# Output projection and FFN of a finished query block, issued between the attention steps of the next block

**Profile.** The page is one execution under the profiler, slowest core; times in us unless marked ns, Lnnn a source line. Parts: engine busy times, 40 slices in busy tenths (PEclk is TensorE's granted clock), DMA queues, the critical chain, the costliest instruction groups (busy, mean ns, idle before and its releaser), DMA issues. The chain is left out here.

```text
span 2639.3 us, 48150 instructions; the slowest of 8 cores (2625.7 to 2639.3 us)
## 1 busy us (share of the span) xinstructions
PE 2373.8 (90%) x16914; PEld 1234.7 (47%) x17046; DVE 1119.2 (42%) x1595; ACT 1608.6 (61%) x2038; POOL 102.4 (4%) x124
## 2 busy tenths in 40 slices
PE   7988884888888888888888878999999999999998
PEld 3433432555555555555555543444444444444444
DVE  4887873444443435444344442323232323232322
ACT  3888887999998999999999961212121212122221
POOL 1212120000000000000000000000000000000000
PEclk9999997999999999999999998999999999999999
DMA  8445346121334221111111027353435353535241
GB/s 173 132 125 160 114 107 194 40 43 34 60 65 89 62 67 28 41 45 37 41 41 41 19 64 224 88 152 88 152 88 153 87 152 88 153 87 163 80 132 64
DMA packets 251341, 249.13 MB, mean 94 GB/s; under 512 B 10340, under 2 KB 209636, under 8 KB 249608
## 3 DMA queue, kind: packets, MB, share of 16 engines
q1 hardware_dynamic: 243944, 220.72, 28.9%
q0 software_dynamic: 7072, 25.17, 6.1%
q10 hardware_dynamic: 96, 0.16, 0.0%
HBM read 220.83 MB, written 69.75 MB: 110 GB/s over the span
## 5 line engine op out<-in xcount | busy, mean ns | idle before, releaser
L732 ACT ACTIVATE sb_PT<-ps_s,sb_farb 128x1024 bf16<-128x1024 f32 x840 | 857.8, 1152 | 26.6 <-PE ps_s L676 26.2
L691 PE MATMUL ps_o<-sb_Vt,sb_PT 128*128 128x129 bf16 x8192 | 655.7, 222 | 25.1 <-DVE sb_oo L775 12.1
L691 PEld LDWEIGHTS ps_o<-sb_Vt,sb_PT 128*128 128x128 bf16 x8192 | 472.3, 98 | 264.9 <-issue 260.4
L676 PE MATMUL ps_s<-sb_qT,sb_kT 64*128 64x512 bf16 x2048 | 404.7, 384 | 109.3 <-ACT sb_P L727 39.5
L1024 ACT ACTIVATE sb_sg<-ps_pg 128x512 f32<-128x512 f32 x176 | 105.1, 597 | 474.4 <-PE ps_pg L954 474.3
L1078 DVE TENSOR_TENSOR sb_actT<-ps_pu,sb_sg 128x512 bf16<-128x512 f32 x176 | 121.7, 692 | 478.7 <-PE ps_pu L962 472.7
L973 PE MATMUL ps_po<-sb_wd,sb_actT 128*128 128x512 bf16 x1377 | 307.8, 379 | 1.6
L765 DVE TENSOR_TENSOR sb_PT<-sb_P,sb_strip 128x1024 bf16<-128x1024 f32 x184 | 218.2, 1222 | 189.7 <-ACT sb_P L727 183.1
L1000 ACT ACTIVATE sb_sg<-sb_hblk 128x1024 f32<-128x1024 f32 x64 | 67.6, 1057 | 343.9 <-DVE sb_hblk L1035 343.9
L312 PE MATMUL ps_pj<-sb_nT,sb_w_in 128*128 128x512 bf16 x1001 | 250.7, 387 | 21.2 <-ACT sb_Vt L384 12.9
L676 PEld LDWEIGHTS ps_s<-sb_qT,sb_kT 64*128 64x128 bf16 x2048 | 123.7, 93 | 252.1 <-issue 222.3
(11 more groups left out here) (107 smaller groups left out, 1793.4 us busy)
## 6 DMA issues: line engine op xcount, KB each, us to landing
sb_wg<-w_gate_b SPq DMA_DIRECT2D x88, 512.0 KB, 4.2
sb_wu<-w_up_b SPq DMA_DIRECT2D x88, 512.0 KB, 5.6
sb_xt<-x SPq DMA_DIRECT2D x32, 512.0 KB, 5.1
sb_hblk<-x SPq DMA_DIRECT2D x32, 512.0 KB, 7.7
out<-sb_hblk SPq DMA_DIRECT2D x32, 512.0 KB, 2.7
sb_A<-a_s SPq DMA_DIRECT2D x32, 256.0 KB, 2.7
sb_U<-u_s SPq DMA_DIRECT2D x32, 256.0 KB, 3.2
sb_H<-h_s SPq DMA_DIRECT2D x32, 256.0 KB, 3.6
```

The lines of the kernel that those rows point to most:

```text
L676: m = pe.matmul(k.ps_s[g % NSL][:, w, :], lhsT=k.kT[rows, h, kt * P:(kt + 1) * P], rhs=k.qT[rows, h, qb * TB:(qb + 1) * TB], start=True, s ...
L691: m = pe.matmul(out_region(k, r), lhsT=k.PT[g % NPT][:, w, s * P:(s + 1) * P], rhs=k.Vt[:, kt, h, 0:129], start=(kt == 0 and r % 3 == 0), ...
L732: act.activation(out=k.PT[g % NPT][:], in_=k.ps_s[g % NSL][:], func=AF.Exp, bias=k.farb[:, h, side:side + 1]).then_inc(k.s_p, 1)
```

**Timings so far.**

| what | value |
|---|---|
| time, median of 3 runs (lowest to highest) | 2797.91 us (2653.2 to 2865.25) |
| the profiled execution | 2640.73 us |
| span of its slowest core, which the profile shows | 2639.3 us |
| granted TensorE clock of that core, mean | 0.981 |
| busy: PE, ACT, DVE, POOL | 2373.8, 1608.6, 1119.2, 102.4 us |

**Reference program.**

```python
s1 = jnp.einsum('bhqd,bhkd->bhqk', q1_blk, k1).astype(jnp.float32) * scale + bias
s2 = jnp.einsum('bhqd,bhkd->bhqk', q2_blk, k2).astype(jnp.float32) * scale + bias
attn = jax.nn.softmax(s1, axis=-1) - lam * jax.nn.softmax(s2, axis=-1)
return jnp.einsum('bhqk,bhkd->bhqd', attn.astype(v.dtype), v)
...
mixed = jnp.concatenate([y_attn, y_lru], axis=-1)
h = h + jnp.einsum('bse,ed->bsd', mixed, w_out[l])
n2 = rms_norm(h, ffn_norm_g[l])
g = jnp.einsum('bsd,df->bsf', n2, w_gate[l])
up = jnp.einsum('bsd,df->bsf', n2, w_up[l])
h = h + jnp.einsum('bsf,fd->bsd', jax.nn.silu(g) * up, w_down[l])
return rms_norm(h, final_norm_g)
```

**Modification.** The units are reordered so that all four heads of a block of queries come one after the other, from the last block to the first. From step `start_step(0)` on, TensorE issues between the scores and the values of each step about 1.08 us of matmuls (`FILL`, five of 512 columns) of the output projection, gate, up and down of the block finished before; after the last step what is left runs alone. The second PSUM slot of the scores becomes the FFN's two banks, so scores then have one slot. The FFN's order is split in two halves of d_ff; all its weights, w_out and w_down too, come in 512 KB pieces through a ring of six buffers. Silu is computed with a tanh on ScalarE and two VectorE operations, and the reciprocal roots of the norms go to GpSimd. The weight casts (DRAM to DRAM) begin in the front, 14 of 46.

The other engines get the FFN's instructions in program order at the step in which TensorE issues them (`resume`). The core of the diff:

```diff
-UNITS = [(h, qb) for h in range(NH) for qb in range(NB)]
+UNITS = [(h, qb) for qb in range(NB - 1, -1, -1) for h in range(NH)]
 NU = len(UNITS)
 NSTEP = NU * NT
-NSL = 2
...
+        if m >= 4 and m % 2 == 0:
+            cast(k, pool, (m - 4) // 2)
...
+FRONT_CASTS = 14
+CAST_AT, CAST_EVERY = 4, 5
...
+FH = (12, 10)
+F0 = (0, 12)
+USES = []
+for _s in range(3):
+    USES += [("O", _s, 0), ("O", _s, 1)]
+USES += [("T", 0), ("O", 3, 0), ("O", 3, 1), ("T", 1), ("T", 2), ("T", 3)]
+for _h in range(2):
+    for _f in range(F0[_h], F0[_h] + FH[_h]):
+        USES += [("G", _f), ("U", _f)]
+    USES += [("D", _h, _n2, _s) for _n2 in range(2) for _s in range(4)]
+NUSE = len(USES)
+LOADS = [("out", eh, n2) for n2 in range(2) for eh in range(2)]
+for _h in range(2):
+    for _p in range(F0[_h] // 2, (F0[_h] + FH[_h]) // 2):
+        LOADS += [("gate", _p), ("up", _p)]
+    LOADS += [("down", _h, _n2, _t) for _n2 in range(2) for _t in range(3)]
+NLOAD = len(LOADS)
+WR = 6
+HR = 5
+FILL = 1.08
+MM, TP = 0.216, 0.058
...
+def close_step(u):
+    base = NT * (u + 1)
+    if u == NU - 1:
+        return base + 3
+    return base + (close_at(u) if u < NH else max(close_at(u), 3))
+def norm_step(u):
+    return close_step(u) + (6 if u < NH else 3)
+def turn_step(u):
+    return close_step(u) + (10 if u < NH else 4)
+def turned_step(u):
+    return turn_step(u) + 1
+def start_step(i):
+    s = turned_step(NH * (i + 1) - 1) + 1
+    return s + s % 2
+FFN_FROM = start_step(0)
+def slot(k, g):
+    return k.ps_f if g < FFN_FROM and g % 2 else k.ps_s
...
+def resume(program, g, due):
+    while due is not None and due <= g:
+        due = next(program, None)
+    return due
...
+    def weights():
+        for i in range(NB):
+            for what in LOADS:
+                n = load(i, *what)
+                yield k.at[k.last[n - WR]] if n >= WR else 60 + 10 * n
+                if i == 0 and what in (("out", 0, 0), ("gate", 0), ("up", 0), ("down", 0, 0, 0)):
+                    sp.wait_ge(k.d_cast[what[0]], 16 * (FC if what[0] == "down" else DC))
+                if n >= WR:
+                    sp.wait_ge(k.s_ffn, k.last[n - WR] + 1)
+                if what[0] == "out":
+                    _, eh, n2 = what
+                    src = k.w_out_v[:, 4 * eh:4 * eh + 4, n2 * 512:(n2 + 1) * 512]
+                    dst = k.wr[n % WR][:].rearrange("p (e n) -> p e n", e=4)
+                elif what[0] == "down":
+                    _, h, n2, t = what
+                    f0, f1 = F0[h] + 4 * t, min(F0[h] + 4 * t + 4, F0[h] + FH[h])
+                    src = k.w_down_v[:, f0:f1, n2 * 512:(n2 + 1) * 512]
+                    dst = k.wr[n % WR][:].rearrange("p (e n) -> p e n", e=4)[:, 0:f1 - f0, :]
+                else:
+                    src = (k.w_gate_v if what[0] == "gate" else k.w_up_v)[:, :, what[1] * 256:(what[1] + 1) * 256]
+                    dst = k.wr[n % WR][:].rearrange("p (j n) -> p j n", j=DC)
+                sp.dma_start(out=dst, in_=src).then_inc(k.d_w[n % WR], 16)
...
+def pool_weave(k, pool):
+    def rstd_heads(u):
+        pool.wait_ge(k.s_var, u + 1)
+        if u:
+            pool.wait_ge(k.s_on, u)
+        pool.tensor_scalar(out=k.rs[:], in0=k.var[:], scalar1=P * EPS, scalar2=None, op0=ALU.add).then_inc(k.s_eps, 1)
+        pool.wait_ge(k.s_eps, u + 2)
+        pool.tensor_tensor(out=k.rs[:], in0=k.rs[:], in1=k.mhalf[:], op=ALU.pow).then_inc(k.s_rstdo, 1)
...
-def pe_attn(k, pe):
+def pe_weave(k, pe):
     def scores(g):
         u, kt = divmod(g, NT)
-        h, qb = UNITS[u]
-        if g >= NSL:
-            pe.wait_ge(k.s_p, g - NSL + 1)
-        if kt == 0 and qb == 0:
-            pe.wait_ge(k.d_q[h], 16)
+        h, _ = UNITS[u]
+        if g > FFN_FROM:
+            pe.wait_ge(k.s_p, g)
+        elif g >= 2:
+            pe.wait_ge(k.s_p, g - 1)
...
+    def open_bank(r):
+        free = range(4 if k.step > NSTEP else 2)
+        b = min(free, key=lambda n: -1 if newest[n] is None else newest[n])
+        if newest[b] is not None:
+            pe.wait_ge(k.s_free, newest[b] + 1)
+        elif b < 2:
+            pe.wait_ge(k.s_p, FFN_FROM)
+        else:
+            pe.wait_ge(k.s_p, NSTEP)
+        newest[b] = r
+        k.bank[r] = (k.ps_f if b < 2 else k.ps_s)[:, b % 2, :]
+        return k.bank[r]
+    def end_use(r, m):
+        m.then_inc(k.s_ffn, 1)
+        k.at[r] = k.step
...
+        def down(h, n2, s):
+            r = use(i, "D", h, n2, s)
+            bank = open_bank(r)
+            for f in range(FH[h]):
+                if s == 0 and n2 == 0:
+                    pe.wait_ge(k.s_free, use(i, "U", F0[h] + f) + 1)
+                w = (slot_of if s == 0 and f % 4 == 0 else slot_now)(i, "down", h, n2, f // 4)
+                m = pe.matmul(bank, lhsT=k.actT[:, f, s * P:(s + 1) * P], rhs=w[:, f % 4, :], start=(f == 0), stop=(f == FH[h] - 1))
+                if f == FH[h] - 1:
+                    end_use(r, m)
+                yield MM
+            for t in range(3):
+                k.last[load(i, "down", h, n2, t)] = r
+        while k.step < start_step(i):
+            yield None
+        pe.wait_ge(k.s_mixa, NH * (i + 1))
+        pe.wait_ge(k.s_y, 4 * (i + 1))
+        for s in range(3):
+            yield from out_projection(s, 0)
+            yield from out_projection(s, 1)
+        yield from turn_norm(0)
+        yield from out_projection(3, 0)
+        yield from out_projection(3, 1)
+        for s in range(1, 4):
+            yield from turn_norm(s)
+        while k.step < k.at[use(i, "T", 3)] + 2:
+            yield None
+        pe.wait_ge(k.s_free, use(i, "T", 3) + 1)
+        for h in range(2):
+            for f in range(F0[h], F0[h] + FH[h]):
+                yield from gate_up("G", "gate", f)
+                yield from gate_up("U", "up", f)
+            for n2 in range(2):
+                for s in range(4):
+                    yield from down(h, n2, s)
+    def ffns():
+        for i in range(NB):
+            yield from ffn(i)
+    def fill(due):
+        while due > 0:
+            cost = next(filler, 0)
+            if cost == 0:
+                k.over = True
+                return 0
+            if cost is None:
+                return 0
+            due -= cost
+        return due
+    filler = ffns()
+    k.over, k.step, due = False, 0, 0.0
+    while not k.over:
+        g = k.step
         if g < NSTEP:
             scores(g)
-            u, kt = divmod(g, NT)
-            if u and kt == close_at(u - 1) + 8:
-                turn(u - 1)
-        if g >= LAG:
+        v = min(g // NT, NU) - 1
+        if v >= 0 and g == turn_step(v):
+            turn(v)
+        due = fill(due + FILL)
+        if LAG <= g < NSTEP + LAG:
             values(g - LAG)
-    turn(NU - 1)
...
+    def tanh(i, f):
+        r = use(i, "G", f)
+        act.wait_ge(k.s_ffn, r + 1)
+        act.wait_ge(own.sem, own.n)
+        if f >= 2:
+            act.wait_ge(k.s_free, use(i, "U", f - 2) + 1)
+        act.activation(out=k.tg[:, f % 2, :], in_=k.bank[r], func=AF.Tanh, scale=0.5).then_inc(k.s_tanh, 1)
...
+    a = ffns()
+    due = next(a)
+    for g in range(k.end):
+        if g < NSTEP:
+            exponentials(g)
+            u, kt = divmod(g, NT)
+            if kt == 20 and u + 1 < NH:
+                strip(u + 1)
+        due = resume(a, g, due)
...
+                for f in range(F0[h], F0[h] + FH[h]):
+                    r = use(i, "G", f)
+                    yield k.at[r]
+                    dve.wait_ge(k.s_tanh, FC * i + f + 1)
+                    dve.scalar_tensor_tensor(out=k.tg[:, f % 2, :], in0=k.tg[:, f % 2, :], scalar=1.0, in1=k.bank[r],
+                                             op0=ALU.add, op1=ALU.mult).then_inc(k.s_free, 1)
+                    r = use(i, "U", f)
+                    yield k.at[r]
+                    dve.wait_ge(k.s_ffn, r + 1)
+                    dve.wait_ge(k.s_free, r)
+                    dve.scalar_tensor_tensor(out=k.actT[:, f - F0[h], :], in0=k.tg[:, f % 2, :], scalar=0.5, in1=k.bank[r],
+                                             op0=ALU.mult, op1=ALU.mult).then_inc(k.s_free, 1)
+                for n2 in range(2):
+                    for s in range(4):
+                        r = use(i, "D", h, n2, s)
+                        yield k.at[r]
+                        add_residual(r, 4 * i + s, n2)
+                        if h == 1 and n2 == 1 and s:
+                            yield k.at[use(i, "D", 1, 1, s - 1)] + 3
+                            finish(i, s - 1)
...
+            if g == scan_step(k, u):
+                backward(u)
+            if 0 <= v < NH and kt == 1:
+                keep_output(v)
+            if is_near(g):
+                add_bias(g)
+        if v >= 0:
+            if g == close_step(v):
+                close(v)
+            elif g == norm_step(v):
+                normalize(v)
+            elif g == turned_step(v):
+                keep_turned(v)
+        due = resume(d, g, due)
```

(293 more changed lines are left out.)

390 lines of the change are left out of this document (95 added, 295 removed).

**Effect.** New time over old: 1.0042, so close to no change.

The change left the time where it was, a trace slower: 2657.17 us median of 9 runs (2654.72 to 2781.7); ratio to the kernel before 1.0042, 95% interval 1.0023 to 1.006.

What follows compares the result with a forecast made beforehand. TensorE was to become the bound in place of ScalarE. Front 470, first steps 154, attention 751, FFN of seven blocks 918 and last block 150 made 2,443 us; 57 for VectorE's absences gave 2,500, range 2,400 to 2,630 us.

Steps and rivals of the forecast that it cites:

- TensorE's own work: Woven steps: TensorE's work per attention step is under 1.10 us, 0.93 where it catches up; it becomes the bound.
- The term for VectorE's absence: Woven steps: VectorE, closing a unit or scanning, is away 4 us and both FFN banks fill; 2 us per unit, 57 us.
- forecast 0.85: Woven steps: attention alone takes an estimated 0.85 us a step, with FFN matmuls filling the gaps.
- 751 + 918 = 1,669: Woven steps: 884 steps of attention at 0.85, 751 us, plus FFN of seven blocks at 131, 918 us.
- 1.2 evictions a step: Woven steps: VectorE evicts some 1.2 FFN banks a step at 0.69 us, besides multiplying near tiles at 1.22 us.
- the forecast's 150 for the last block: End of the kernel: the last block's FFN runs alone with its norms, 150 us.
- the 470 that the sum had: Start of the kernel: the front takes 470 us, unchanged.
- not 154: Attention before the first FFN: 140 steps at 1.10 us, 154 us.
- The other side as the forecast put it: Woven steps: VectorE and ScalarE, in program order, hold banks and score slot; 2.2 us a step, about 2,720 us; slower 0.09.

**Why the prediction was wrong.**

The forecast was 2,500 us (2,400 to 2,630), faster by over 2% with a chance of 0.80. Measured were 2,657 us, no gain. It had the mechanism, and it had TensorE's own work right within 7 us. What failed is the term for what the woven steps lose beyond that work, to waits and to the clock behind them: 57 us, where the trace shows 185.

**The main cause of the outcome is a burst on VectorE.** At the end of each attention unit VectorE copies the unit's output out of PSUM (1.36 us) and, in the change, closes the unit right behind it (about 4.2 us). For 5.6 us it evicts no FFN result. The FFN has two PSUM banks; TensorE fills both, stands up to 3.8 us, and behind the wait runs its next matmuls at half clock (five in 2.31 us, not 1.25). With one number changed, the close (and what hangs on it) three steps later and the same work, the kernel took 2,580 us in place of 2,657: ratio to the kernel before 0.9714 (0.9647 to 0.9782) in place of 1.0042. TensorE's waits for FFN banks fell from 44 to 6 us. With nothing moved and VectorE's work on the close and the bias cut short, it took 2,562 us.

**The term for VectorE's absence failed.** The forecast saw this mechanism ("when it closes a unit or scans it is away for 4 us, and both FFN banks fill") and gave it 2 us for each of 28 units, 57 us (28 x 2 is 56). Four steps behind the copies lost 4.6 us in a unit, the mean of units 8 to 23. The copies that stand ahead of the close were not in the 4 us, nor was the half clock behind each wait.

**TensorE's own work was sized right.** An undisturbed step is 0.32 us scores, 1.09 five FFN matmuls, 0.55 values, 1.96 us; with VectorE's work cut short the median step is still 1.96 us. So attention takes 0.87 us of a step (forecast 0.85), an FFN matmul 0.218 us, and four transposes lengthen a step by 0.22. For the 881 steps with the 4,087 FFN matmuls and 332 transposes in them that makes 1,676 us, an estimate from the trace; the forecast had 751 + 918 = 1,669. The steps took 1,861 us. The 185 us between them (us above that estimate, on the slowest core):

| where | as the change stands | close three steps later | VectorE's work cut short |
|---|---|---|---|
| steps 4 to 7 of units 5 to 23, behind the copies | 75 | 0 | 13 |
| steps without an FFN matmul (55, 54, 55 of them) | 57 | 52 | 54 |
| the rest | 53 | 60 | 32 |
| together | 185 | 112 | 99 |

The rest is spread over the changes of blocks and the near steps, and was not taken apart. The forecast's 1.2 evictions a step were a misreading too, though not part of its sum: VectorE took 498 FFN results in the 881 steps, 0.57 a step.

**Steps without FFN matmuls were put at nothing.** While the FFN of the next block waits for its last head, and then for its norms, a step has no FFN matmul. Such a step takes 1.80 us (median), though TensorE's own work in it is 0.87. The FFN has taken the second score slot, and with one slot the scores wait for ScalarE to finish the exponential of the step before:

```profile
1466.67 0.39 PE L884 MATMUL ps_s<-sb_q,sb_kT 64*128 64x512 bf16 x2 [0.85 <-ACT sb_PT L1072]
...
1467.22 1.11 ACT L1072 ACTIVATE sb_PT<-ps_s,sb_farb 128x1024 bf16<-128x1024 f32 x1 [0.69 <-PE ps_s L884]
...
1468.47 0.39 PE L884 MATMUL ps_s<-sb_q,sb_kT 64*128 64x512 bf16 x2 [0.85 <-ACT sb_PT L1072]
```

In the kernel before, with two slots, the median of the same 881 steps is about 1.0 us. The forecast named the single slot only on its slower side. That a second slot would bring these 50 to 60 us back was not tried.

One part of the 0.32 us of the scores can be seen: the weight loads stand still for 0.23 us behind each pair of scores, which use the array as two halves of 64 rows, while the next matmuls use all 128. The Trainium skill, TensorEngine Tiling (Array Packing), Key Properties, says that switching the tiling mode drains TensorE; the 0.23 us is in line with it, but no run here used another shape for the scores, so that the switch is the reason is not shown.

**So the ceiling was about where the forecast had it; what the woven steps lose kept the kernel from it.** Front 430 us, the first 142 steps 158 (as measured with the casts spread out), TensorE's own 1,676 and the forecast's 150 for the last block make about 2,414 us, an estimate; the forecast had 2,443 before its waits. The best kernel here took 2,559, and 108 of the 145 us between lie in the woven steps. Seven blocks of FFN and 881 steps took 967 + 950 = 1,917 us apart; woven they took 1,861 us as the change stands, 1,788 us with the close moved.

**Start and end.** Up to the first FFN the sum was 624 us, measured 616; that is luck, for two errors cancel. The front ended at 430 us, 40 less than the 470 that the sum had. The 142 steps then took 186 us, not 154, because the weight casts (DRAM to DRAM), moved forward to one every five steps, kept the DMA engines full. The second backward scan got its data 69 us after their issue, and TensorE stood 21 us. With the casts spread out alone, the 142 steps took 158 us and the kernel, by its ratio of 0.9942 (0.9896 to 0.9988), about 2,630. The last block, alone at the end, took 177 us and not 150. TensorE's waits behind the last scores, us in total, times, longest:

```profile
PE ps_f L965 <- DVE sb_nb L1216: 6.7, 2, 4.4
PE ps_t L908 <- DVE sb_on L1169: 4.4, 1, 4.4
PE ps_s L951 <- DMA sb_wr<-w_out_b: 2.8, 1, 2.8
```

The norms of this block have no other work beside them. These waits are 14 of the 27 us; how the other 13 come about was not tried.

**The other side as the forecast put it** was a step of 2.2 us, in which VectorE and ScalarE hold banks and the score slot. That is nearer to the measured 2.11 us than the 1.96 (1,726 us over 881 steps) of the forecast. VectorE held the two banks; the single score slot held the steps without FFN matmuls, and TensorE's waits for the exponentials, 34 us between 700 and 2400 us, stayed at 29 when the close moved.

With close and casts both mended the kernel took 2,559 us, ratio 0.9643 (0.958 to 0.9705): the overlap is worth some 3.6% in the best form tried, not the 5.3% that 2,500 against 2,640.73 would have been.

**What to carry to other kernels.**

Before work is woven into the gaps of an engine, read from the timeline how long that engine's own instructions take from start to start when nothing holds them; the gap is the step less that, not the idle share of another engine. Count the steps that will carry none of the woven work as well: they pay for the buffers that it took. Where one engine evicts for two streams in program order, its longest unbroken run of other work must be shorter than what the free banks cover; splitting or shortening that run was enough here. A transfer that was harmless when spread over a long stage can hold a scan or a load when it is moved to where many others start.

**What was not expected of the hardware.**

- A wait of 3.49 us costs more than itself: behind it TensorE ran five 512-column matmuls in 2.31 us in place of 1.25, and values took 1.07 in place of 0.62. Over the 881 woven steps the clock was at half for 123 us, with the close three steps later for 55.
- The casts, DRAM to DRAM through the software queue, took 64.5% of the time of the 16 DMA engines for 7.73 MB between 430 and 530 us, and with the rest the engines were full (share 0.94 to 1.07 in every 10 us from 440 to 510); 0.9 MB of loads for a scan then needed about 69 us.
